# Scale and scaled blocks of the second normalisation in PSUM, mean subtracted out of PSUM by VectorE, next weight tile rounded behind the third block

**Profiler page.** One profiled execution on the slowest core, in us unless ns is written; L12 is line 12 of the kernel. 1 busy time (PEld: TensorE's weight loads), 2 busy tenths in 40 slices (PEclk: granted clock), 3 DMA queues, 4 the chain that ended last, 5 costly groups with the idle time before them and its releaser, 6 DMA issues.

```text
span 1571.6 us, 26024 instructions
## 1 busy us (share of the span) xinstructions
PE 1519.0 (97%) x10314; PEld 1457.2 (93%) x10314; DVE 1001.5 (64%) x1943; ACT 665.0 (42%) x1220; POOL 892.6 (57%) x385
## 2 busy tenths in 40 slices
PE   7999999999999999999898999999999999999996
PEld 7999988999999999999888998889989999999996
DVE  4974775347776777754448747752578767777444
ACT  5534443334444544433345354434444445444333
POOL 6556444455455666677656454444454555666674
PEclk9999999999999999999999999999999999999999
DMA  7433453444454444454434335443435444444542
GB/s 279 130 121 121 143 174 108 151 136 137 139 171 153 136 136 148 146 159 148 134 108 134 108 108 178 155 135 123 130 129 178 136 146 138 136 148 147 156 153 75
DMA packets 66257, 223.60 MB, mean 142 GB/s; under 512 B 8024, under 2 KB 12632, under 8 KB 66136
## 3 DMA queue, kind: packets, MB, share of 16 engines
q1 hardware_dynamic: 66136, 221.93, 44.2%
HBM read 206.33 MB, written 15.58 MB: 141 GB/s over the span
## 4 chain that ended last, share of the span: by engine, by line
PE 86%; DVE 7%; ACT 2%; issue 2%; DMA 1%; POOL 1%; SPq 0%; ACTq 0%; DVEq 0%
PE gps L1311 25%; PE gps L1313 24%; PE gps L1312 24%; PE xp L1543 2%; PE xp L1485 1%; PE xp L1545 1%; DMA raw<-in_w 1%; PE xp L1535 1%; PE xp L1446 1%; DVE zc L998 1%; DVE s L1120 1%; PE xp L1456 1%; POOL wlo L612 1%; PE gps L1435 1%; PE xp L1435 1%
## 5 line engine op out<-in xcount | busy, mean ns | idle before, releaser
L612 POOL TENSOR_TENSOR wlo<-raw,whi 128x1024 fp32r<-128x1024 f32 x362 | 877.5, 2426 | 660.2 <-ACT whi L633 408.2
L1311 PE MATMUL gps<-xh,whi 128*128 128x320 f32 (+1 forms) x2000 | 643.6, 322 | 20.5 <-DVE xl L843 8.3
L1313 PE MATMUL gps<-xh,wlo 128*128 128x320 f32 (+1 forms) x2000 | 625.7, 313 | 0.0
L1312 PE MATMUL gps<-xl,whi 128*128 128x320 f32 (+1 forms) x2000 | 625.5, 313 | 0.0
L633 ACT ACTIVATE whi<-raw 128x1024 fp32r<-128x1024 f32 x258 | 272.4, 1056 | 362.5 <-PE gps L1313 307.8
L1311 PEld LDWEIGHTS gps<-xh,whi 128*128 128x128 f32 x2000 | 381.6, 191 | 32.9 <-issue 16.7
L1312 PEld LDWEIGHTS gps<-xl,whi 128*128 128x128 f32 x2000 | 383.2, 192 | 3.2
L1313 PEld LDWEIGHTS gps<-xh,wlo 128*128 128x128 f32 x2000 | 382.3, 191 | 0.0
L1311 PE MATMUL gps<-ah,whi 128*128 128x320 f32 x640 | 199.0, 311 | 0.6
L1312 PE MATMUL gps<-al,whi 128*128 128x320 f32 x640 | 197.8, 309 | 0.0
L1313 PE MATMUL gps<-ah,wlo 128*128 128x320 f32 x640 | 197.7, 309 | 0.0
(11 more groups left out here) (302 smaller groups left out, 1866.3 us busy)
## 6 DMA issues: line engine op xcount, KB each, us to landing
raw<-in_w SPq DMA_DIRECT2D x362, 512.0 KB, 3.5
s<-in_st SPq DMA_DIRECT2D x24, 512.0 KB, 4.4
out_ss<-s SPq DMA_DIRECT2D x24, 512.0 KB, 2.7
con<-in_cst SPq DMA_DIRECT2D x4, 526.0 KB, 5.3
out_sp<-pst SPq DMA_DIRECT2D x24, 64.0 KB, 2.6
mix<-in_x SPq DMA_DIRECT2D x4, 320.0 KB, 4.8
out_y<-mix SPq DMA_DIRECT2D x8, 160.0 KB, 1.9
ee<-in_cst SPq DMA_DIRECT2D x1, 224.0 KB, 3.8
```

What stands on the lines that cost most here:

```text
L612: nc.gpsimd.tensor_tensor(wlo[:, c % RING, :, :], raw[:, c % RING, :, :], whi[:, c % RING, :, :].bitcast(F32), ALU.subtract).then_inc(lo_d ...
L1311: M(out, hi, xhi, start=start, stop=False)
L1312: M(out, hi, xlo, start=False, stop=False)
L1313: return M(out, lo, xhi, start=False, stop=stop)
```

**Timings so far.**

| | us |
|---|---|
| median of 3 runs | 1572.56 |
| the profiled execution | 1573.41 |
| its span in the profile | 1571.6 |
| TensorE busy | 1519.0 (97%) |
| VectorE busy | 1001.5 (64%) |
| ScalarE busy | 665.0 (42%) |
| GpSimd busy | 892.6 (57%) |
| TensorE in the chain that ended last | 86% |
| VectorE in the chain that ended last | 7% |

**Computes.**

```python
def _layer_norm(x, g, b):
    mu = jnp.mean(x, -1, keepdims=True)
    xc = x - mu
    var = jnp.mean(jnp.square(xc), -1, keepdims=True)
    return xc * lax.rsqrt(var + LN_EPS) * g + b

def _layer(x, ...):
    mix = _mixers(x, ...)                      # projections, chunked recurrences, gates, w_out
    h = _layer_norm(ALPHA * x + mix, ln1_g, ln1_b)
    ff = jnp.square(jax.nn.relu(h @ w_up)) @ w_down
    return _layer_norm(ALPHA * h + ff, ln2_g, ln2_b)   # feeds the next layer, or is y
```

**Change tried.** In `normalize`, and in what feeds it, five things differ. The inverse standard deviation of the second normalisation is written to the PSUM bank `xp[2]` instead of `rs` in SBUF. VectorE shifts five blocks instead of three, by one instruction that reads the mean out of `xp[0]`: three of them ahead of the wait for the scale, two between later blocks; GpSimd shifts three blocks instead of five, still in SBUF with `sq`. The scaled block goes to one of three PSUM banks in turn, with a wait from the fourth block on until the bank has been read. ScalarE's `xh` (or `y`) and VectorE's `xl` read that bank. VectorE's variance waits for the first of ScalarE's two results only. And ScalarE rounds the weight tile of slot 2 of the next layer behind the third block of the normalisation instead of ahead of the statistics.

```diff
--- before.py
+++ after.py
@@ -352,7 +352,10 @@
 
 HALF = KD // 2
 TG = T + 2
-SHIFT_DVE = 3
+SHIFT_DVE = 5
+SPREADS = 3
+EARLY_SHIFTS = 3
+WEIGHTS_BEHIND = 2
 HEADS_PER_LAYER = 3 * H
 
 
@@ -505,6 +508,11 @@
 
             return xp[1 + m % 2][:, 0:T]
 
+        def spread(m):
+
+            return xp[(3, 4, 1)[m % SPREADS]][:, 0:T]
+
+        inverse = xp[2][:, 0:T]
         total = kt[:, :, :].rearrange("p a c -> p (a c)")[:, 0:T]
         squares_sum = ee[:, 0:T]
 
@@ -767,18 +775,20 @@
                 nc.scalar.activation(sq[:, :], xp[0][:, 0:T], ACT.Copy, scale=-1.0 / KD).then_inc(ln_shift, 1)
                 act.wait_ge(ln_var, q + 1)
                 link(nc.scalar.activation(rs[:, :], rs[:, :], ACT.Ln, bias=eps[:, 0:1]))
-                nc.scalar.activation(rs[:, :], rs[:, :], ACT.Exp, scale=-0.5).then_inc(ln_rstd, 1)
+                nc.scalar.activation(inverse if which else rs[:, :], rs[:, :], ACT.Exp, scale=-0.5).then_inc(ln_rstd, 1)
 
             def normalize(layer):
 
                 for m in range(KD):
                     act.wait_ge(ln_scaled, KD * layer + m + 1)
                     if layer == DEPTH - 1:
-                        nc.scalar.activation(mix[:, m, :], mix[:, m, :], ACT.Identity,
+                        nc.scalar.activation(mix[:, m, :], spread(m), ACT.Identity,
                                              bias=bias_of(layer, 1, m)).then_inc(y_ready, 1)
-                    else:
-                        nc.scalar.activation(xh[:, m, 0:T], mix[:, m, :], ACT.Identity,
-                                             bias=bias_of(layer, 1, m)).then_inc(x_hi, 1)
+                        continue
+                    nc.scalar.activation(xh[:, m, 0:T], spread(m), ACT.Identity,
+                                         bias=bias_of(layer, 1, m)).then_inc(x_hi, 1)
+                    if m == WEIGHTS_BEHIND:
+                        split_hi(layer * NSLOT + NSLOT - 1 + RING)
 
             split_hi(0)
             for k in range(KD):
@@ -797,7 +807,8 @@
                         if not crossed(slot_i):
                             for i in earlier:
                                 evict_second(layer, i)
-                        split_hi(layer * NSLOT + slot_i + RING)
+                        if ends_norm(slot_i) != 1:
+                            split_hi(layer * NSLOT + slot_i + RING)
                         for _ in range(tiles_in(item[1])):
                             evict(layer, tile)
                             tile += 1
@@ -1227,30 +1238,48 @@
 
             def statistics(layer, which):
                 q = 2 * layer + which
-                dve.wait_ge(ln_shift, 2 * (q + 1))
+                dve.wait_ge(ln_shift, 2 * q + (1 if which else 2))
                 dve.wait_ge(ln_sqsum, q + 1)
                 V.scalar_tensor_tensor(out=rs[:, :], in0=xp[1][:, 0:T], scalar=1.0 / DM, in1=hh[:, :],
                                        op0=ALU.mult, op1=ALU.subtract).then_inc(ln_var, 1)
 
             def normalize(layer):
 
-                for m in range(SHIFT_DVE):
-                    last = V.tensor_tensor(mix[:, m, :], mix[:, m, :], sq[:, :], ALU.add)
-                link(last)
+                shifted_at = {}
+
+                def shift(m):
+
+                    chain[0] += 1
+                    shifted_at[m] = chain[0]
+                    V.scalar_tensor_tensor(out=mix[:, m, :], in0=xp[0][:, 0:T], scalar=-1.0 / KD, in1=mix[:, m, :],
+                                           op0=ALU.mult, op1=ALU.add).then_inc(dve_chain, 1)
+
+                dve.wait_ge(ln_shift, 2 * (2 * layer + 2))
+                for m in range(EARLY_SHIFTS):
+                    shift(m)
                 dve.wait_ge(ln_rstd, 2 * layer + 2)
                 for m in range(KD):
                     if m >= SHIFT_DVE:
                         dve.wait_ge(ln_shifted, (KD - SHIFT_DVE) * layer + m - SHIFT_DVE + 1)
-                    V.scalar_tensor_tensor(out=mix[:, m, :], in0=mix[:, m, :], scalar=gain_of(layer, 1, m), in1=rs[:, :],
+                    else:
+                        dve.wait_ge(dve_chain, shifted_at[m])
+                    if m >= SPREADS:
+                        if layer == DEPTH - 1:
+                            dve.wait_ge(y_ready, m - SPREADS + 1)
+                        else:
+                            dve.wait_ge(x_lo, 2 * KD * (layer + 1) + m - SPREADS + 1)
+                    V.scalar_tensor_tensor(out=spread(m), in0=inverse, scalar=gain_of(layer, 1, m), in1=mix[:, m, :],
                                            op0=ALU.mult, op1=ALU.mult).then_inc(ln_scaled, 1)
                     if m and layer < DEPTH - 1:
                         low_part(layer, m - 1)
+                    if m and m + EARLY_SHIFTS - 1 < SHIFT_DVE:
+                        shift(m + EARLY_SHIFTS - 1)
                 if layer < DEPTH - 1:
                     low_part(layer, KD - 1)
 
             def low_part(layer, m):
                 dve.wait_ge(x_hi, KD * (layer + 1) + m + 1)
-                V.scalar_tensor_tensor(out=xl[:, m, 0:T], in0=mix[:, m, :], scalar=bias_of(layer, 1, m),
+                V.scalar_tensor_tensor(out=xl[:, m, 0:T], in0=spread(m), scalar=bias_of(layer, 1, m),
                                        in1=xh[:, m, 0:T].bitcast(F32), op0=ALU.add, op1=ALU.subtract).then_inc(x_lo, 1)
 
             act_parts = [0]
```

**Estimate beforehand.** The prediction took the kernel as bound by TensorE, with gains only where TensorE has nothing to do: 1572.56 less 2.8 between the layers and 1.4 at the end gives 1568.4 us, range 1566.6 to 1571.0.

**After the run.** New time over old: 0.9959, so close to no change.

The changed kernel takes 0.9959 of the time of the kernel before (95% interval 0.9950 to 0.9969), which is 1566.1 us on the 1572.56 us given above. The interval in us is 1564.7 to 1567.7. The medians of the runs are 1568.07 us (9 runs, 1564.12 to 1569.22) and 1572.76 us (9 runs); they differ by 4.7 us, less than the 6.4 us of the ratio. The ratio is taken from fast runs alone, and one run of the kernel before, at 2096.61 us, is not among them. The forecast was 1568.4 us, with a range that began at 1566.6; as a ratio it forecast 0.9974, and 0.9959 was measured.

The account below looks back on a forecast made before the run.

Parts of the forecast that it names:

- the mechanism: Between the layers and at the end: one PSUM input frees VectorE's chain from GpSimd, so TensorE and the kernel's end come earlier.
- VectorE's operations: On the chain: about 0.5 us expected for each with one PSUM input; ten at the end of 0.46 to 0.5 us.
- the time at half clock: Between the layers: full clock assumed to return as long after TensorE's start as before; the matmuls end near 794.2, 2.8 us gained.
- The start of TensorE between the layers: After the statistics chain: TensorE begins near 784.4 us instead of 786.59, 2.2 us earlier.
- the mean: Between the layers, ahead of the subtractions: stays as it is, at 780.5 us.
- a stall that the forecast rightly took away: Between the layers: the 2.65 us low part under GpSimd's rounding, which left TensorE waiting until 789.54, goes.
- The end of the kernel: Last layer: ten VectorE operations follow from 1561.8, the last scaling ends near 1566.7 instead of 1568.1 us; 1.4 us gained.
- The strongest way to be slower: On the chain: PSUM operands don't escape GpSimd, bank waits and late rounding add some 1.5 us; 1574 us, still within 2%.

**Why the prediction was wrong: the mechanism was right and the sum too small.**

**What failed.** The mechanism came out as forecast. What failed is the size of the terms: VectorE's operations were taken as 0.5 us apart where they start 0.40 or 0.46 us apart, the variance was said to stay where it was and came 0.2 us earlier at both places, and the time at half clock was taken from the kernel before. The forecast summed 4.2 us; the two stretches gained 6.34.

**The main cause of the measured gain.** VectorE was held up by GpSimd where both of its inputs were in SBUF while GpSimd read SBUF, on a chain on which TensorE, or the end of the kernel, waits. The change gives each of those operations one input in PSUM. Three subtractions of the mean went from 2.94 to 1.28 us, and two scalings from 2.10 to 1.01. A low part (a block minus its rounded copy) had taken 2.65 us while GpSimd formed a rest tile (weights minus their rounded part); all low parts now take 0.55. With GpSimd's subtractions left out of the old kernel and every operand still in SBUF, the three subtractions took 1.28 us as well in the last layer, where GpSimd then does nothing, so it is GpSimd and not SBUF that cost the time. With the changed kernel's scale and scaled blocks put back into SBUF alone, one scaling took 2.66 us while GpSimd formed the rest tile, and the ratio rose from 0.9959 (0.9950 to 0.9969) to 0.9980 (0.9969 to 0.9991). The Trainium skill, "SBUF — State Buffer", "Who interferes with whom", states that a VectorE instruction with two SBUF inputs contends with a GpSimd instruction that reads SBUF, and one with at most one SBUF input doesn't outside the two-port modes. The traces agree, with 1.14 us for the subtraction beside GpSimd's against 0.48, and 480 to 554 ns for all the changed kernel's subtractions, scalings and low parts, which have one PSUM input.

**How the gain divides.** All times here count from a mark, the start of VectorE's last add ahead of the statistics, in one profiled execution of each kernel. The stretch between the layers fell from 18.86 to 15.03 us and the one at the end from 14.10 to 11.59, together 6.34 us. With the placement of scale and scaled blocks alone they were 15.96 and 13.09, a gain of 3.91. With the new subtractions and the late rounding, but without that placement, they were 16.27 and 12.46, a gain of 4.23. The two gains add up to 8.1 and not to 6.34. At the end they nearly add, 1.01 and 1.64 against 2.51. The excess lies between the layers, 2.90 and 2.59 against 3.83, and most of it in what TensorE needed for the pair of tiles from its start: 10.40 us before, 9.42 changed, 8.35 with the placement alone, at a shorter time at half clock. That 1.07 us is the clock's and not the placement's, so the 2.90 us can't be put down to the placement in full. The late rounding alone is worth 0.21 us of TensorE's start: with it undone, the ratio was 0.9953 (0.9937 to 0.9968), no different from that of the change.

**Point by point.**

- That the chain of statistics, subtraction, scale, rounding of a block and low part sets TensorE's start between the layers and the end of the kernel, and that one PSUM input frees VectorE: right. All 34 subtractions, scalings and low parts stayed between 480 and 554 ns.
- The start of TensorE between the layers, forecast 2.2 us earlier: it was 2.85. The subtractions were sized by their duration, about 0.5 us. The records of neighbouring VectorE operations overlap in the timeline: a subtraction lasts 0.48 us but the next starts 0.40 us after it, a scaling 0.55 and 0.46. Three subtractions delayed the first scaling by 1.20 us (780.12 to 781.32), where the forecast gave them about 1.5. That is 0.3 of the 0.65 us, and the next point has 0.2 of it. The other 0.15 lie between the first scaling and TensorE's start, 1.84 us where the forecast left 2.0.
- That the mean (it is the variance's start that was read) stays where it is, at 780.5 us: wrong. ScalarE's rounding of the weight tile had stood in front of its square of the last block, and its move let VectorE's variance start 2.17 us after the mark instead of 2.38. At the end of the kernel no rounding stands there, and the variance still came 0.19 us earlier (2.16 after the mark instead of 2.35), because it no longer waits for the second of ScalarE's two results. Between the layers this second edit is worth nothing: with the rounding put back and the shorter wait kept, the variance started 2.38 us after the mark, as before. The forecast had given neither edit a term.
- The time at half clock, forecast to be as long after TensorE's start as before, 5.8 us: it was 5.2, and the pair of weight tiles then took 9.42 us instead of the 9.8 of the forecast, 0.4 us more gained. This term is not a constant. From TensorE's restart to the end of the pair, 8.35 us were measured with only the placement and 8.90 with the rounding put back, at a mean granted clock of 0.64 and 0.67 over the first 4.1 and 4.8 us of it. The long low part that the change removes had let TensorE stand idle for 1.01 us inside the pair, a stall that the forecast rightly took away.
- The end of the kernel, forecast 1.4 us: it was 2.51, the largest miss. The forecast had the last scaling end 0.9 us later, counted from the mark, than it did (9.2 us against 8.31): 0.7 us because it took intervals of up to 0.5 us for the three subtractions and the ten operations behind them where 0.40 and 0.46 were measured, and 0.2 us for a variance that does not move. The other 0.2 us lie between the last scaling's end and the end of the span, 3.47 us before and 3.28 changed. They look like scatter and not gain: with the rounding put back, which leaves this part of the code as it is in the changed kernel, it was 3.53.
- The strongest way to be slower, PSUM operands that do not escape GpSimd, together with new waits for a free bank and a late rounding in the way: none was there. VectorE shows no idle time ahead of any scaling, and with the rounding put back the ratio was 0.9953, no different from that of the change.

So every term went the forecast way, and all were too small: 4.2 us forecast, 6.34 measured. The range's lower end, 1566.6 us, lay 0.5 us above 1566.1, and inside the interval of 1564.7 to 1567.7. By the times alone the miss of the range is within the noise; the errors of the terms above are seen in the traces.

**What stays open.** The profiled execution of the changed kernel lost 1.62 us in untouched work of the second layer, and the granted clock in the mixers there was lower (0.83 and 0.91 over two pieces of 20 us, against 0.91 over two before). Between the layers too the clock fell at different places: ahead of TensorE's restart in the kernel before and in the changed one (mean granted clock 0.65 and 0.80 while it stood idle), but only 1.5 us behind it with the rounding put back, where the first matmuls still start 0.15 us apart. Why, no run here tells. The same holds for the 0.3 us by which the stretch between the layers was shorter with the rounding put back ahead of the statistics (14.72 against 15.03 us).

No run moves only the two subtractions from GpSimd to VectorE. An estimate from the rows: at the end they put two operations of 0.40 us on VectorE's chain, and GpSimd's subtractions, now 0.86 us each and undisturbed, would have delivered five blocks in time, so that this part of the change may have cost some 0.8 us there instead of gaining any.

**What to carry to other kernels.**

Where a chain on VectorE has two-input operations in SBUF and GpSimd reads SBUF beside it, look at the least and the greatest duration of the line: 0.54 and 2.65 us for one shape says held up, not slow. One input in a spare PSUM bank freed it here, at hardly any cost in the operation itself (0.55 against 0.54 us). Sum a chain by the distance from start to start and not by durations, and give each moved wait and each moved instruction in the diff its own term: here the distances made up about 1.0 and the two earlier variances 0.4 of the 2.1 us between 4.2 forecast and 6.34 measured.

**What the runs showed of the hardware.**

- A held-up VectorE operation lasts until GpSimd's is over. In three kernels one began 0.08 to 0.30 us after GpSimd had started on a rest tile and ended 0.34 or 0.35 us after GpSimd's end: 789.48 against 789.13 before, 789.55 against 789.20 with scale and scaled blocks back in SBUF, and 783.59 against 783.25 with GpSimd's subtractions left out.
- The hold-up works both ways. GpSimd's subtraction had a median of 1.102 us over ten cases before, and of 0.858 us (852 to 862 ns) once VectorE had a PSUM input.
- GpSimd's memsets did not hold VectorE up: with GpSimd's subtractions left out, its two memsets ran from 779.74 to about 780.7 and VectorE's first subtraction started beside them at its usual time, 0.41 us after the variance; of six subtractions in that run only one was long (481, 483 and 2633 ns as least, median and greatest). The long one was the third, which began at 780.96, after GpSimd had started on the rest tile at 780.69. The second had begun at 780.56, ahead of that start, and took 0.48 us.
- A hold-up of 2.1 us on VectorE (2.66 instead of 0.54) cost TensorE an idle time of 0.46 us only, since TensorE was at half clock with blocks in hand. In the kernel before, a hold-up of the same size came two blocks earlier in the pair, and TensorE stood idle for 1.01 us.
